# A decode-and-prefill transformer layer on one core: the causal mask added by VectorE in PSUM instead of by TensorE matmuls

## What was changed

The two matmuls that add the causal mask (identity times mask, bf16, 128 columns) to the last 128 columns of the two score banks go. The score matmul (nsa) or the matmul of the cumulated gates (fox) now closes the accumulation and signals. VectorE adds the mask to the last 128 columns of both banks in PSUM with one operation ahead of its maximum, and waits for its own result by a semaphore (`link`).

```diff
@@ VectorE
             def largest(m):
                 v, W = 2 * m, P * (unit(2 * m)[3] + 1)
                 dve.wait_ge(sem("att_scored"), v + 2)
+                last = ps[:, score_bank(v):score_bank(v) + 2, W - P:W]
+                link(nc.vector.tensor_tensor(last, last, view(causalb[:, :], 0, [[0, 2], [1, P]]), ALU.add))
                 nc.vector.reduce_max(row_max[:, v:v + 2], ps[:, score_bank(v):score_bank(v) + 2, 0:W], AX.X,
                                      negate=True).then_inc(sem("att_max"), 1)
@@ TensorE, scores(v)
                 for j in (0, 1):
                     h, part = unit(v + j)[1], slice(64 * j, 64 * j + 64)
                     QX, KX, k = (QXF, KXF, h // 2) if fox else (QXN, KXN, 2 * br + h // 4)
-                    nc.tensor.matmul(ps[:, score_bank(v + j), 0:W], QX[part, h // 2, i * P:i * P + P], KX[part, k, 0:W],
-                                     start=True, stop=False, skip_group_check=True)
-                for j in (0, 1):
-                    h, bank = unit(v + j)[1], ps[:, score_bank(v + j), :]
-                    if fox:
-
-                        nc.tensor.matmul(bank[:, 0:W], selb[:, h * P:h * P + P], cumb[:, 0:W],
-                                         start=False, stop=False, skip_group_check=True)
-                    nc.tensor.matmul(bank[:, W - P:W], identb[:, :], causalb[:, :], start=False, stop=True,
-                                     skip_group_check=True).then_inc(sem("att_scored"), 1)
+                    q = nc.tensor.matmul(ps[:, score_bank(v + j), 0:W], QX[part, h // 2, i * P:i * P + P],
+                                         KX[part, k, 0:W], start=True, stop=not fox, skip_group_check=True)
+                    if not fox:
+                        q.then_inc(sem("att_scored"), 1)
+                if fox:
+                    for j in (0, 1):
+                        h = unit(v + j)[1]
+                        nc.tensor.matmul(ps[:, score_bank(v + j), 0:W], selb[:, h * P:h * P + P], cumb[:, 0:W],
+                                         start=False, stop=True, skip_group_check=True).then_inc(sem("att_scored"), 1)
```

## What the kernel has to compute

```python
def blk(qb_, pb):
    p = pb[0]
    s = jnp.einsum('bqhd,bkhd->bhqk', qb_, k) * scale
    s = s + jnp.take(cum_t, p, axis=2)[..., None] - cum_t[:, :, None, :]
    s = jnp.where(kpos[None, None, None, :] <= p[None, None, :, None], s, NEG)
    a = jax.nn.softmax(s, axis=-1).astype(v.dtype)
    return jnp.einsum('bhqk,bkhd->bqhd', a, v)
```

## Where the time went without the edit

| | us |
|---|---|
| median of 3 runs | 1190.27 (1189.93 to 1190.41) |
| the profiled execution, its own time | 1188.87 |
| its span in the profile | 1187.1 |
| TensorE matmuls busy | 1150.5 (97%) |
| VectorE busy | 542.2 (46%) |
| ScalarE busy | 423.0 (36%) |
| granted TensorE clock, mean, share of full speed | 0.991 |

### Its profile

The page is one execution under the profiler, slowest core; times in us unless marked ns, Lnnn a source line. Parts: engine busy times, 40 slices in busy tenths (PEclk is TensorE's granted clock), DMA queues, the critical chain, the costliest instruction groups (busy, mean ns, idle before and its releaser), DMA issues.

```text
span 1187.1 us, 23286 instructions
## 1 busy us (share of the span) xinstructions
PE 1150.5 (97%) x9427; PEld 1068.8 (90%) x9427; DVE 542.2 (46%) x845; ACT 423.0 (36%) x776; POOL 153.5 (13%) x159
## 2 busy tenths in 40 slices
PE   8999999999999999999989899999999999999996
PEld 7999999999999999996546556989999999999996
DVE  5443423334333854354455766585433333343334
ACT  5322221223233742224433556464222212222333
POOL 0110100001011000122212312200101000010113
PEclk9999999999999999999998999999999999999999
DMA  7332222323123143314753220312322223232222
GB/s 284 107 104 73 89 81 91 110 93 106 58 90 120 54 138 121 99 66 134 171 164 105 108 72 1 125 55 72 106 71 98 81 80 132 73 106 71 67 93 90
DMA packets 50464, 117.53 MB, mean 99 GB/s; under 512 B 8362, under 2 KB 27178, under 8 KB 44850
## 3 DMA queue, kind: packets, MB, share of 16 engines
q1 hardware_dynamic: 48354, 112.68, 29.0%
q10 hardware_dynamic: 2032, 3.74, 0.8%
HBM read 107.79 MB, written 7.97 MB: 98 GB/s over the span
## 4 chain that ended last, share of the span: by engine, by line
PE 89%; DVE 4%; issue 2%; SPq 2%; DMA 1%; ACT 1%; DVEq 0%; ACTq 0%
PE ps L1675 69%; PE ps L1736 5%; PE ps L2211 3%; PE ps L1950 2%; PE ps L1701 2%; PE ps L1984 2%; PE ps L1917 1%; PE ps L1934 1%; SPq L637 1%; DVE Y L1147 1%; PE ps L1767 1%; DVE PTS L541 1%; DMA X<-X 1%; PE ps L1865 1%; DMA RAW<-in_w_gu 0%
## 5 line engine op out<-in xcount | busy, mean ns | idle before, releaser
L469 ACT CAST WH<-RAW 128x1024 fp32r<-128x1024 f32 (+2 forms) x176 | 167.6, 952 | 500.4 <-PE ps L1675 486.8
L1675 PE MATMUL ps<-XH,WH 128*128 128x260 f32 x1600 | 323.7, 283 | 1.3 <-ACT WH L469 1.3
L1675 PE MATMUL ps<-XH,WL 128*128 128x260 f32 x1600 | 322.4, 283 | 0.0
L1675 PE MATMUL ps<-XL,WH 128*128 128x260 f32 x1600 | 321.8, 283 | 0.0
L472 DVE TENSOR_TENSOR WL<-RAW,WH 128x1024 fp32r<-128x1024 f32 (+2 forms) x176 | 195.5, 1111 | 145.5 <-ACT WH L469 144.0
L1675 PEld LDWEIGHTS ps<-XH,WH 128*128 128x128 f32 x1600 | 247.1, 188 | 1.9 <-issue 1.5
L1675 PEld LDWEIGHTS ps<-XH,WL 128*128 128x128 f32 x1600 | 246.6, 188 | 0.0
L1675 PEld LDWEIGHTS ps<-XL,WH 128*128 128x128 f32 x1600 | 246.0, 188 | 0.0
L1575 POOL TENSOR_TENSOR UL<-HT,UH 128x520 f32 (+1 forms) x44 | 57.8, 1314 | 622.1 <-ACT UH L844 622.1
L1675 PE MATMUL ps<-UL,WH 128*128 128x260 f32 x664 | 133.8, 283 | 0.0
L1675 PE MATMUL ps<-UH,WL 128*128 128x260 f32 x664 | 133.4, 282 | 0.0
(11 more groups left out here) (313 smaller groups left out, 1379.6 us busy)
## 6 DMA issues: line engine op xcount, KB each, us to landing
RAW<-in_w_gu SPq DMA_DIRECT2D x42, 1024.0 KB, 4.8
RAW<-in_w_down SPq DMA_DIRECT2D x16, 768.0 KB, 4.6
RAW<-in_w_down SPq DMA_DIRECT2D x16, 640.0 KB, 4.3
RAW<-in_w_in SPq DMA_DIRECT2D x10, 1024.0 KB, 4.8
KF<-in_fox_k SPq DMA_DIRECT2D x16, 256.0 KB, 4.2
VF<-in_fox_v SPq DMA_DIRECT2D x16, 256.0 KB, 4.1
RAW<-in_w_out SPq DMA_DIRECT2D x4, 1024.0 KB, 5.9
H<-in_x SPq DMA_DIRECT2D x4, 520.0 KB, 7.5
```

The source lines that it names most:

```text
L469: nc.scalar.copy(hi[:, 0:width], RAW[:, slot, j, 0:width]).then_inc(w_hi, 1)
L1675: q = nc.tensor.matmul(ps[:, 2 * slot + half, 0:HALF], w[:, par, cols], x[:, kt0 + kt, half * HALF:(half + 1) * HALF], start=first and kt ...
```

## Timing with the edit

The edit cost 0.81% of the run time.

| | us |
|---|---|
| before, median of 6 runs | 1190.2 (1189.93 to 1190.41) |
| after, median of 6 runs | 1199.26 (1196.67 to 1203.88) |
| ratio | 1.0081, 95% interval 1.0063 to 1.0098 |
| the profiled execution after, its own time | 1203.88 (span 1202.1) |

The change made the kernel 9 us slower. The profiled execution is the longest of the six, so sizes are taken from the medians and from stretches that ran at the full clock; the page and the trace serve for the mechanism.

What follows compares the result with a forecast made beforehand. TensorE was taken as the fuller engine on average, with VectorE coming to set half of the 32 later steps. Terms +7.2, -2.1 and a 1.0 us gain made net +4.1 us: 1194.5 us, range 1187.5 to 1202.

Steps and rivals of the forecast that it cites:

- credit to TensorE: Attention steps without mask matmuls: TensorE keeps 0.13 us a step in half the 32 later steps (-2.1 us), first 16 gain 1.0.
- VectorE's term: Later 32 attention steps: half come to be set by VectorE and lengthen by the whole 0.45 us each, +7.2 us.
- The price of the addition: VectorE in each of 48 attention steps: 0.41 us operation plus 0.04 us start after its predecessor, 21.6 us in all.
- that wait of 1.0 us: First 16 attention steps: TensorE waits 1.0 us for rows X from memory anyway, capping the gain there near 1 us.

## Afterwards

### Why it became slower, and where the prediction was right and wrong

**The main cause.** VectorE got one operation of 0.42 us more in each of 48 steps, and in about half of the 32 later (nsa) steps of attention it has too little idle time to take it, though TensorE is the fuller engine there on average (97% busy against VectorE's 85% in 11 of them near the end). Its instructions run one behind the other in the trace, so the results that the other engines wait for (copied transposes, row maxima, reciprocals) come later by the operation and its hand-over. The original kernel with an addition of 0.41 us on spare data in each step, outside the way from scores to exponentials and with all of TensorE's matmuls kept, took 1198.64 us against 1189.88: a ratio of 1.008, against 1.0081 of the change itself.

**Direction: right.** The prediction said that VectorE's addition would outweigh what TensorE saves and put the chance of slower at 0.65. It came out 0.81% slower (1190.2 to 1199.26 us), inside the range of 1187.5 to 1202 but at about twice the forecast distance (+4.3 us forecast, +9.1 us measured). Of the 4.8 us between, 3.1 are a credit to TensorE that did not arrive, and the rest goes with VectorE's term, sized too small (7.2 against 8.8 us).

**The price of the addition: right.** It was taken as 0.41 us plus 0.04 us of hand-over. The trace has 0.42 us, and from its start to that of the maximum 0.46 us (728.51 to 728.97). The Trainium skill, page "VectorE: DVE Perf Modes", section "The TRN2 errata", gives (N + 151)/0.96 ns for an fp32 addition of two tensors, at N of 512 and 2048; worked out for N = 256 that is an estimate of 424 ns, and the trace agrees with its median of 423 ns. The addition on spare data, with both operands in f32 and outside PSUM, took 406 ns, 4% under that estimate.

**What TensorE saves: credited, and a step that failed.** The prediction counted 0.13 us a step, the distance from the first mask matmul to the next work, and credited 2.1 us in half of the later steps and 1.0 us in the first 16. With no mask anywhere the kernel took 1188.66 us against 1190.46, by the ratio of 0.9987 (0.9974 to 1.0) about 1.5 us less, so about that is in it without the addition. With the addition the runs show none of it: with TensorE's matmuls kept beside the addition the kernel took 1200.09 us, with a ratio to before of 1.0081 as without them. The first 16 steps, changed alone, gave 1189.9 us against 1190.46, a ratio of 0.9999 (0.9989 to 1.0009). There the price per step was right, and the credit was not: in the trace 11 of the 15 intervals from one step's row maxima to the next step's are shorter by 0.10 to 0.17 us, but 4 are longer by 0.45 to 0.52, and behind them TensorE waits for the rows X from memory (the product with X begins at 582.41 us, 582.35 before). The prediction took that wait of 1.0 us as the limit of a gain; but with the product held to the arrival of X, time saved ahead of it would only lengthen the wait.

**Which steps VectorE sets: about half, as forecast, but the term was too small.** The prediction let half of the later steps lengthen by the whole 0.45 us, +7.2 us. The addition on spare data cost 8.8 us, and if the first 16 steps add nothing to that, as the change in them alone added nothing, it is 0.27 us on average over each of the 32. In 11 of them near the end, with the granted clock at 1.00 before and after, the same work took 29.6 us instead of 26.9, 0.25 us a step: of 4.5 us of new VectorE work 1.8 us went into its idle time and 2.7 us into the length. The average hides two kinds of steps. These are the row maxima of the last five steps (start us, us, instruction), before and after:

```profile
713.77 1.21 DVE L1337 TENSOR_REDUCE row_max<-ps 128x2 f32<-128x1024 f32 x1
716.95 0.41 DVE L1337 TENSOR_REDUCE row_max<-ps 128x2 f32<-128x256 f32 x1
719.53 0.68 DVE L1337 TENSOR_REDUCE row_max<-ps 128x2 f32<-128x512 f32 x1
721.46 0.95 DVE L1337 TENSOR_REDUCE row_max<-ps 128x2 f32<-128x768 f32 x1
723.72 1.21 DVE L1337 TENSOR_REDUCE row_max<-ps 128x2 f32<-128x1024 f32 x1
```

```profile
726.06 1.23 DVE L1339 TENSOR_REDUCE row_max<-ps 128x2 f32<-128x1024 f32 x1
728.97 0.42 DVE L1339 TENSOR_REDUCE row_max<-ps 128x2 f32<-128x256 f32 x1
732.01 0.69 DVE L1339 TENSOR_REDUCE row_max<-ps 128x2 f32<-128x512 f32 x1
734.41 0.96 DVE L1339 TENSOR_REDUCE row_max<-ps 128x2 f32<-128x768 f32 x1
737.14 1.22 DVE L1339 TENSOR_REDUCE row_max<-ps 128x2 f32<-128x1024 f32 x1
```

The first interval is 0.27 us shorter, the other three are 0.46, 0.47 and 0.47 longer. Of the 11 intervals up to the last maximum six are longer by 0.38 to 0.49 us, one by 0.30, and four lie between 0.27 shorter and 0.02 longer. So near the end it was about half the steps at the full price, and the rest took the operation into idle time. The 1.6 us by which the term missed over all 32 steps are not traced to single steps; the granted clock, below, may be part of them.

**The granted clock: a side effect that the prediction left out.** In the profiled execution after the change the clock stood at 0.50, the lower of its two levels (1.2 GHz), from 678 to 690 us:

```profile
678.00:690.00 12.00, 11.50 (x61) 7.49 (x60) 7.16 (x19) 6.49 (x24) 3.37 (x4) 0.50 0.38 148
```

Just before, at 676.35, TensorE's transposes had waited 1.8 us. A wait of that kind did not lower it everywhere: with the addition on spare data the same transposes waited 1.6 us, and the clock stayed at 1.00 behind them:

```profile
676.00:690.00 14.00, 11.92 (x104) 7.04 (x107) 9.68 (x23) 8.15 (x29) 4.89 (x6) 1.00 0.34 126
```

The Trainium skill, page "TensorE: Matmul & The Clock Gate", Part 1, says that the clock is at full or half rate, by how busy TensorE has been; the trace agrees on the two levels, 1.00 and 0.50. The work from the transposes there to the decoded values took 17.9 us against 14.4 before the change, 3.5 us more. With the addition on spare data, at the full clock, it took 14.9 us (674.2 to 689.1), so the clock goes with the larger part of the 3.5. The execution that fell to 0.50 there was the longest of the six with the change, 1203.88 us at a mean clock of 0.980, and the shortest, 1196.67 us, had 0.989. The clock goes with the spread and with a part of the median. The bulk is not its doing: with the addition on spare data one execution took 1198.04 us at a mean clock of 0.990, and seven executions of the original at 0.989 took 1189.1 to 1193.25 us, with a median of 1190.73, against the 1196.67 of the change at 0.989. By that single execution about 6 of the 9.1 us are left at the same mean clock, an estimate. How many the clock has stays open: filler matmuls in two of TensorE's waits did not bring it back (1199.71 us), so that run does not price it.

### What to carry to other kernels

Work moved from the fuller engine to the less full one is only free where the receiving engine has idle time in the same steps; read the busy time stage by stage, and then step by step. A stretch with VectorE at 61% took the operation at no cost, though 4 of its 15 intervals grew, since a wait for memory stood behind it; one at 85% grew by 2.7 us. What the giving engine saves is better read from a run without the work (here 1.5 us) than from its issue distance (6.2), and what it saved ahead of a wait for memory was lost here. An addition of the same size on spare data, with nothing else changed, prices such a move before it is built.

### What was not expected of the hardware

The lower clock comes and goes between executions of one and the same kernel: the six executions after the change had mean clocks from 0.980 to 0.989 and times from 1203.88 to 1196.67 us, and 14 filler matmuls of 512 columns ahead of a slow stretch left it at 0.57 from 680 to 688 us. Ninety-six matmuls of 128 columns, each 0.22 us long in the trace, cost 1.5 us of time in all (0 to 3.1 by the interval).
